# Merge, output projection and final norm in one stage over three pieces of tokens

## The chip, the cores and the metric

The kernel runs on one NeuronCore of a Trainium2 chip. The metric is the device time of one execution in microseconds (us). TensorE (PE) multiplies, VectorE (DVE), ScalarE (ACT) and GpSimd (POOL) do the elementwise work, and SyncE (SP) and ACT issue transfers, each on a queue of its own.

## What is computed

One layer of a hybrid decoder trunk, on 1024 prompt tokens and 8 sequences of 8 sample tokens (1088 tokens in all, D_MODEL = 2048), then a final RMSNorm. The change is in the last lines of the layer:

```python
z = rms_norm(h, norm_g) @ w_in          # all inputs of the branches, and gate_a, gate_b
ya = (y * silu(g_r)) @ w_proj_a         # y: RWKV-7 recurrence, 1024 wide
yb = (u * s * silu(g_g)) @ w_proj_b     # s: chunked spatial gating, 1024 wide
m = sigmoid(gate_a) * ya + sigmoid(gate_b) * yb
h = h + m @ w_out
out = rms_norm(h, final_norm_g)
```

## The kernel before

Features lie on the 128 partitions and tokens along the free dimension, so 2048 features are 16 tiles (KT = 16, KH = 8 for the 1024-wide inputs). The 1088 tokens are padded to TP = 1092, three blocks of 364 columns (NCH). The program is a row of stages (`phase_...`), each a block with one instruction stream per engine and a barrier of all engines at its end; a stage hands its result to the next through DRAM. `phase_in` writes z, `phase_rwkv` writes yT, `phase_sgu` writes sT; these three are untouched. The last three are:

- `phase_merge`: 32 groups, even ones for `w_proj_a` on yT and odd ones for `w_proj_b` on sT. A group is one output tile of 128 features over all tokens: 8 k-tiles. DVE multiplies the sums by the gate (L1500) and adds the two parts (L1506) into mT, which ACT stores.
- `phase_out`: 16 groups of 16 k-tiles on mT. DVE adds the residual (L1574), ACT squares it (L1542) and stores hT, POOL sums the squares over the features (L1559).
- `phase_final`: reads hT again; one matmul of the squares with a matrix of 1/2048 (L1615), square root on ACT (L1622), reciprocal on DVE (L1632), then 16 outputs (L1639), which ACT stores.

All products are made in 32 bits from halves: a weight w is split into wh (rounded to fp32r) and wl = w - wh, the other operand x into xh and xl, and three products are summed, wh xh + wh xl + wl xh. In `Gemm`, `load` (L152, on SP) brings a group's weights into one of two `raw` buffers, `split` (L157, L159, on DVE) makes wh and wl, `products` (L171, on PE) runs 3 products x 3 column blocks for each k-tile. `Operand.feed` (L1425, L1432, on ACT) brings x and makes xh, and DVE makes xl (L1445).

Each engine runs its stream in order. SP holds, for each group, a weight load that waits until wl of the group two before is made (`lo_ready`), and in the merge the gate's load:

```python
def load(self, sp, g, i, s):
    sp.wait_ge(self.lo_ready[s], i)
    sp.dma_start(self.raw[s][:, :], tile_of(self.wt, g)).then_inc(self.w_loaded[s], 16)
```

The stores of mT, hT and the output are in ACT's stream. The groups run in hardware loops of two groups (`in_slots`), one for each buffer.

Of the kernel before, what the change touches and what calls it, by code (L numbers as in the profile page):

```python
# [26 lines left out]
P = 128  # L27
D_MODEL, D_R, D_G = 2048, 1024, 1024
KT = D_MODEL // P
# [8 lines left out]
ZO = 4  # L38
# [1372 lines left out]
class Operand:  # L1411


    def __init__(self, nc, sc, tag, tiles, xh, xl, gm, ring):
        self.nc, self.tiles, self.xh, self.xl, self.gm = nc, tiles, xh, xl, gm
        self.ring = [sc.sb(f"{tag}_xs{n}", [P, TP]) for n in range(ring)]
        self.loaded = [sc.sem(f"{tag}_x_loaded{n}") for n in range(ring)]
        self.xh_ready, self.pad_ready = sc.sem(f"{tag}_xh_ready"), sc.sem(f"{tag}_pad_ready")

    def feed(self, act):  # L1420

        r, tiles = len(self.ring), self.tiles

        def load(n):
            act.dma_start(self.ring[n % r][:, 0:TOK], tiles[n]).then_inc(self.loaded[n % r], 16)  # L1425

        for n in range(r):
            load(n)
        act.wait_ge(self.pad_ready, r)
        for n in range(len(tiles)):  # L1430
            act.wait_ge(self.loaded[n % r], 16 * (n // r + 1))
            self.nc.scalar.activation(self.xh[:, n, :], self.ring[n % r][:, :], ACT.Copy).then_inc(self.xh_ready, 1)  # L1432
            if 1 <= n <= len(tiles) - r:
                act.wait_ge(self.gm.x_ready, n)
                load(n - 1 + r)

    def pad(self, engine):
        for b in self.ring:
            engine.memset(b[:, TOK:TP], 0.0).then_inc(self.pad_ready, 1)

    def split(self, dve, first, end):

        for n in range(first, end):
            dve.wait_ge(self.xh_ready, n + 1)
            dve.tensor_tensor(self.xl[:, n, :], self.ring[n % len(self.ring)][:, :], self.xh[:, n, :].bitcast(F32),  # L1445
                              SUB).then_inc(self.gm.x_ready, 1)


def phase_merge(nc, z, yT, sT, wt, mT):

    with ExitStack() as stack:
        sc = Scope(nc, stack)
        xh, xl = sc.sb("mg_xh", [P, KT, TP], F32R), sc.sb("mg_xl", [P, KT, TP], F32R)
        gm = Gemm(nc, sc, "mg", wt, KH, xh, xl, (0, KH))
        op = Operand(nc, sc, "mg", [d[n, :, 0:TOK] for d in (yT, sT) for n in range(KH)], xh, xl, gm, 4)
        gate = [sc.sb(f"mg_gate{s}", [P, TP]) for s in range(2)]
        part = [sc.sb(f"mg_part{s}", [P, TP]) for s in range(2)]
        mo = sc.sb("mg_out", [P, TP])
        gate_loaded = [sc.sem(f"mg_gate_loaded{s}") for s in range(2)]
        sig_ready, m_ready, stored = sc.sem("mg_sig_ready"), sc.sem("mg_m_ready"), sc.sem("mg_m_stored")  # L1460

        with nc.Block() as block:
            @block.sync
            def _(sp):
                def load(g, i, s):
                    gm.load(sp, g, i, s)
                    sp.wait_ge(gm.evacuated[s], i)
                    sp.dma_start(gate[s][:, :], tile_of(z, i + (T_GA, T_GB)[s])[:, ZO:ZW]).then_inc(gate_loaded[s], 16)

                in_slots(sp, 2 * KT, load)  # L1470

            @block.scalar
            def _(act):
                op.feed(act)

                def step(g, i, s):
                    act.wait_ge(gate_loaded[s], i * 16 + 16)
                    nc.scalar.activation(gate[s][:, :], gate[s][:, :], ACT.Sigmoid).then_inc(sig_ready, 1)
                    if s == 1:
                        act.wait_ge(m_ready, i + 1)  # L1480
                        act.dma_start(tile_of(mT, i), mo[:, :]).then_inc(stored, 16)

                in_slots(act, 2 * KT, step)
                act.wait_ge(stored, KT * 16)

            @block.gpsimd
            def _(pool):
                op.pad(pool)

            @block.vector  # L1490
            def _(dve):
                for s in range(2):
                    gm.split(dve, 0, s)
                    op.split(dve, s * KH, s * KH + KH)

                def evacuate(g, i, s):
                    dve.wait_ge(gm.group_done[s], i + 1)
                    dve.wait_ge(sig_ready, g + 1)
                    dve.wait_ge(m_ready, i)
                    dve.tensor_tensor(pieces(part[s][:, :]), gm.sums(s), pieces(gate[s][:, :]),  # L1500
                                      MUL).then_inc(gm.evacuated[s], 1)
                    if s == 1:
                        for n in range(2):
                            dve.wait_ge(gm.evacuated[n], i + 1)
                        dve.wait_ge(stored, i * 16)
                        dve.tensor_tensor(mo[:, :], part[0][:, :], part[1][:, :], ADD).then_inc(m_ready, 1)  # L1506

                evacuate_and_split(dve, gm, 2 * KT, evacuate)
# [209 lines left out]
```

## Time and profile before

| what | us |
|---|---|
| median of 3 runs (lowest, highest) | 4152.35 (4150.67, 4154.87) |
| span of the profiled execution | 4145.3 |
| PE busy in it | 3927.6 (95%) |
| DVE, ACT, POOL busy | 1452.6, 459.1, 421.4 |

The span is from the first to the last instruction in the trace of one execution; no other time of that execution is given, and the median of the runs lies 7.05 us above its span. A line of the page's groups reads: line, engine, operation, out<-in, shapes, count | busy us, mean ns of one | idle us of the engine before them, and what ended it. PEclk is the granted clock of PE, where 1.00 is 2.4 GHz and 0.50 is 1.2 GHz. PE is at 8 or 9 tenths nearly everywhere, with lower slices in the recurrence and around the last stages.

### The profile page before, as it was taken

The numbers are of one execution on the slowest core, as the hardware profiler recorded it, in microseconds if no ns is written. First come the engines' busy times: TensorE is split into PE (matmuls) and PEld (weight loads), VectorE is DVE, ScalarE is ACT, GpSimd is POOL, SyncE is SP. The second block draws the span as 40 slices with busy tenths as digits, with TensorE's granted clock in tenths as the row PEclk, the third lists the DMA queues.
The fourth block names the chain that finished last, engine by engine and source line by source line (L and its number), as shares of the span: only waits on it lengthen the run. The fifth ranks groups of instructions, "written<-read, shape, count | busy, mean of one in ns | idle before, by whom it ended". The sixth has DMA issues, their size and how long they took to land. (4 is left out here: it accounts for less than half of the span.)

```text
span 4145.3 us, 59925 instructions
## 1 busy us (share of the span) xinstructions
PE 3927.6 (95%) x26462; PEld 3802.6 (92%) x26462; DVE 1452.6 (35%) x1723; ACT 459.1 (11%) x655; POOL 421.4 (10%) x300
## 2 busy tenths in 40 slices
PE   8999999999999999999996999999996699979994
PEld 7999999999999999999995888888885599979994
DVE  5121122112112112112116776777753733341123
ACT  2000000000000000000002333333322410020000
POOL 0000000000000000000003333333323200002110
PEclk9999999999999999999998999999997799999997
DMA  4112112112111111111102111111114433343225
GB/s 158 63 65 75 62 62 78 62 62 77 63 62 74 66 62 69 71 62 68 72 32 60 27 28 25 25 28 28 28 35 164 158 127 110 116 171 108 84 73 210
DMA packets 153965, 318.17 MB, mean 77 GB/s; under 512 B 98928, under 2 KB 99200, under 8 KB 140032
## 3 DMA queue, kind: packets, MB, share of 16 engines
q1 hardware_dynamic: 108816, 206.91, 15.2%
q10 hardware_dynamic: 44464, 108.51, 7.0%
q8 instruction: 95, 1.56, 0.2%
q0 software_dynamic: 576, 1.08, 0.1%
q14 instruction: 14, 0.11, 0.0%
HBM read 227.51 MB, written 88.96 MB: 76 GB/s over the span
## 5 line engine op out<-in xcount | busy, mean ns | idle before, releaser
L171 PE MATMUL in_acc<-in_xh,in_wh 128*128 128x364 f32 x4272 | 948.7, 330 | 1.7 <-issue 1.7
L171 PE MATMUL in_acc<-in_xl,in_wh 128*128 128x364 f32 x4272 | 941.7, 328 | 0.0
L171 PE MATMUL in_acc<-in_xh,in_wl 128*128 128x364 f32 x4272 | 941.5, 328 | 0.0
L171 PEld LDWEIGHTS in_acc<-in_xh,in_wh 128*128 128x128 f32 x4272 | 744.0, 188 | 6.0 <-issue 2.5
L171 PEld LDWEIGHTS in_acc<-in_xl,in_wh 128*128 128x128 f32 x4272 | 742.5, 188 | 0.0
L171 PEld LDWEIGHTS in_acc<-in_xh,in_wl 128*128 128x128 f32 x4272 | 740.7, 188 | 0.0
L310 DVE TENSOR_TENSOR in_stage<-in_acc,in_rstd 128x1092 f32<-128x1092 f32 x89 | 115.3, 1296 | 1689.2 <-PE in_acc L171 1689.1
L517 ACT ACT_TABLE_LOAD x17 | 21.8, 1283 | 2129.5 <-DVE mix L502 2129.2
L1132 POOL MEMSET gn_eps<- 128x1 f32 x1 | 0.1, 98 | 2182.6 <-POOLq L126 2182.6
L159 DVE TENSOR_TENSOR in_wl<-in_raw,in_wh 128x2048 fp32r<-128x2048 f32 x89 | 204.0, 2292 | 3.0
L171 PE MATMUL out_acc<-out_xh,out_wh 128*128 128x364 f32 x768 | 171.6, 332 | 22.0 <-DVE out_xl L1445 20.4
L171 PE MATMUL mg_acc<-mg_xh,mg_wh 128*128 128x364 f32 x768 | 171.4, 331 | 21.1 <-DVE mg_xl L1445 18.8
L754 PEld LDWEIGHTS bank<-t,at 128*128 128x128 f32 x1312 | 156.4, 193 | 23.0 <-issue 14.8
L765 PE MATMUL bank<-tt,p 128*128 128x128 f32 x1312 | 172.0, 276 | 4.3 <-DVE p L774 4.3
L171 PE MATMUL mg_acc<-mg_xl,mg_wh 128*128 128x364 f32 x768 | 170.2, 330 | 0.0
L171 PE MATMUL out_acc<-out_xl,out_wh 128*128 128x364 f32 x768 | 170.2, 330 | 0.0
L171 PE MATMUL out_acc<-out_xh,out_wl 128*128 128x364 f32 x768 | 170.1, 330 | 0.0
L171 PE MATMUL mg_acc<-mg_xh,mg_wl 128*128 128x364 f32 x768 | 169.9, 329 | 0.0
L754 PE MATMUL bank<-t,at 128*128 128x128 f32 x1312 | 162.7, 277 | 4.0 <-ACT t L741 4.0
L765 PEld LDWEIGHTS bank<-tt,p 128*128 128x128 f32 x1312 | 158.2, 192 | 7.1 <-issue 5.8
L171 PEld LDWEIGHTS out_acc<-out_xh,out_wh 128*128 128x128 f32 x768 | 134.5, 190 | 23.8 <-issue 17.8
L171 PEld LDWEIGHTS mg_acc<-mg_xh,mg_wh 128*128 128x128 f32 x768 | 133.9, 189 | 23.3 <-issue 16.5
(220 smaller groups left out, 4160.3 us busy)
## 6 DMA issues: line engine op xcount, KB each, us to landing
in_raw<-in_w_in SPq DMA_DIRECT2D x89, 1024.0 KB, 4.8
z<-in_stage ACTq DMA_DIRECT2D x89, 548.0 KB, 2.7
mg_gate<-z SPq DMA_DIRECT2D x32, 546.0 KB, 3.6
mg_raw<-in_w_proj SPq DMA_DIRECT2D x32, 512.0 KB, 4.8
out_raw<-in_w_out SPq DMA_DIRECT2D x16, 1024.0 KB, 5.0
zin<-z SPq DMA_DIRECT2D x17, 812.5 KB, 5.5
mT<-mg_out ACTq DMA_DIRECT2D x16, 546.0 KB, 6.1
hT<-out_xs ACTq DMA_DIRECT2D x16, 546.0 KB, 3.4
```

The source lines that it names most:

```text
L159: dve.tensor_tensor(self.wl[s][:, :], self.raw[s][:, :], self.wh[s][:, :].bitcast(F32), SUB).then_inc(self.lo_ready[s], 1)
L171: mm = pe.matmul(self.acc[s][:, c, 0:NCH], w[s][:, k * P:(k + 1) * P], x[:, kx, c * NCH:(c + 1) * NCH], start=(k == 0 and w is self.wh and ...
L310: dve.tensor_tensor(pieces(stage[s][:, ZO:ZW]), gm.sums(s), pieces(rstd[:, :]), MUL).then_inc(gm.evacuated[s], 1)
L517: nc.scalar.activation(lr[0:HEAD, 0, :], mix[0:HEAD, T_LR, :], ACT.Tanh).then_inc(lr_ready, 1)
L754: mm = pe.matmul(by(LL[f], 4)[:, p % 4, :], at[:, p, :], t[:, p, :], start=True, stop=True)
L765: mm = pe.matmul(by(LT[f], 4)[:, p % 4, :], pl[n][:, p, :], pb(tt, c)[:, p, :], start=True, stop=True)
L1132: pool.memset(eps[:, :], GN_EPS).then_inc(filled, 1)
```

## The change

The three last stages become one, `phase_tail`. It goes over the tokens in three pieces (384, 384 and 320 columns). In each piece come 16 merge units and then 16 output units, 96 units u in all. A merge unit does both projections of one output tile (8 k-tiles each, in two PSUM banks), an output unit one tile of m @ w_out (16 k-tiles): each is 48 matmuls as wide as the piece. m goes straight into mh and ml in SBUF, h stays in SBUF, and the final norm of a piece is made in the next piece's merge units. All weights are loaded and split once in each piece, three times in all. The split's wh moves from DVE to ACT (`high`); wl stays on DVE (`low`). The x operand of the next piece is loaded and split in the output units. Stores of the output move from ACT's queue to SP's. All of it is written out without loops.

The new code, cut to its core (m_low is DVE's ml = mo - mh; the removed functions are printed above):

```diff
+class Tail:
...
+    PIECES = ((0, 384), (384, 384), (768, 320))
+    W = 384
...
+        self.raw = two("tl_raw", [P, KT * P])
+        self.wh, self.wl = two("tl_wh", [P, KT * P], F32R), two("tl_wl", [P, KT * P], F32R)
+        self.ring = [sc.sb(f"tl_ring{n}", [P, W]) for n in range(4)]
+        self.gate, self.part, self.mo = two("tl_gate", [P, 2, W]), two("tl_part", [P, 2, W]), two("tl_mo", [P, W])
+        self.xr, self.sq = two("tl_xr", [P, W]), two("tl_sq", [P, W])
+        self.h = sc.sb("tl_h", [P, KT, W])
+        self.ssq, self.rs = sc.sb("tl_ssq", [P, W]), sc.sb("tl_rs", [P, W])
+        self.o = [sc.sb(f"tl_o{n}", [P, W]) for n in range(4)]
...
+        self.acc = [[sc.ps(f"tl_acc{s}{j}", [P, 512]) for j in range(2)] for s in range(2)]
+        self.ms = sc.ps("tl_ms", [P, 512])
...
+def phase_tail(nc, z, yT, sT, w_proj, xT, w_out, final_g, outT):
...
+        piece = lambda u: u // (2 * KT)
+        is_out = lambda u: u % (2 * KT) >= KT
+        merge_of = lambda q, g: q * 2 * KT + g
+        out_of = lambda q, g: q * 2 * KT + KT + g
+        done = lambda q, g: q * KT + g + 1
+        width = lambda q: PIECES[q][1]
+        span = lambda q, at=0: slice(at + PIECES[q][0], at + PIECES[q][0] + PIECES[q][1])
...
+                def load(u):
+                    q, g, s = piece(u), u % KT, u % 2
+                    after(sp, tl.lo_ready, u - 1)
+                    if is_out(u):
+                        sp.dma_start(tl.raw[s][:, :], w_out[g]).then_inc(tl.w_loaded[s], 16)
+                        after(sp, tl.h_ready, done(q, g) - 2)
+                        sp.dma_start(tl.xr[s][:, 0:width(q)], xT[g, :, span(q)]).then_inc(tl.xr_loaded[s], 16)
+                    else:
+                        sp.dma_start(tl.raw[s][:, :].rearrange("p (j c) -> p j c", j=2),
+                                     w_proj[2 * g:2 * g + 2].rearrange("j p c -> p j c")).then_inc(tl.w_loaded[s], 16)
+                        after(sp, tl.part_ready, done(q, g) - 2)
+                        for j, tile in ((0, T_GA), (1, T_GB)):
+                            sp.dma_start(tl.gate[s][:, j, 0:width(q)], z[tile + g, :, span(q, ZO)]
+                                         ).then_inc(tl.gate_loaded[s], 16)
+
+                def store(q, n):
+                    sp.wait_ge(tl.o_ready, done(q, n))
+                    sp.dma_start(outT[n, :, span(q)], tl.o[n % 4][:, 0:width(q)]).then_inc(tl.stored[n % 4], 16)
+
+                sp.dma_start(tl.g_sb[:, :], final_g).then_inc(tl.g_loaded, 16)
+                for u in range(NU):
+                    load(u)
+                    if not is_out(u) and piece(u):
+                        if u % KT >= 4:
+                            store(piece(u) - 1, u % KT - 4)
+                    elif piece(u) and u % KT < 4:
+                        store(piece(u) - 1, u % KT + KT - 4)
...
+                def feed(q, n):
+                    i = q * KT + n
+                    if i >= 4:
+                        act.wait_ge(tl.x_ready, i - 3)
+                    act.dma_start(tl.ring[n % 4][:, 0:width(q)], (yT if n < KH else sT)[n % KH, :, span(q)]
+                                  ).then_inc(tl.x_loaded[n % 4], 16)
+                def x_high(q, n):
+                    i = q * KT + n
+                    act.wait_ge(tl.x_loaded[n % 4], 16 * (i // 4 + 1))
+                    after(act, tl.group_done, merge_of(q, 0) - KT)
+                    nc.scalar.activation(tl.xh[:, n, 0:width(q)], tl.ring[n % 4][:, 0:width(q)], ACT.Copy).then_inc(tl.xh_ready, 1)
+                def high(u):
+                    s = u % 2
+                    act.wait_ge(tl.w_loaded[s], 16 * (u // 2 + 1))
+                    after(act, tl.group_done, u - 1)
+                    nc.scalar.activation(tl.wh[s][:, :], tl.raw[s][:, :], ACT.Copy).then_inc(tl.hi_ready, 1)
+                def gates(u):
+                    q, g, s = piece(u), u % KT, u % 2
+                    act.wait_ge(tl.gate_loaded[s], 32 * ((q * KT + g) // 2 + 1))
+                    nc.scalar.activation(tl.gate[s][:, :, 0:width(q)], tl.gate[s][:, :, 0:width(q)],
+                                         ACT.Sigmoid).then_inc(tl.sig_ready, 1)
+                def m_high(u):
+                    q, g = piece(u), u % KT
+                    act.wait_ge(tl.m_ready, done(q, g))
+                    nc.scalar.activation(tl.mh[:, g, 0:width(q)], tl.mo[g % 2][:, 0:width(q)], ACT.Copy).then_inc(tl.mh_ready, 1)
+                def square(u):
+                    q, g = piece(u), u % KT
+                    act.wait_ge(tl.h_ready, done(q, g))
+                    after(act, tl.ssq_ready, done(q, g) - 2)
+                    nc.scalar.activation(tl.sq[g % 2][:, 0:width(q)], tl.h[:, g, 0:width(q)], ACT.Square).then_inc(tl.sq_ready, 1)
+                def root(q):
+                    w = slice(0, width(q))
+                    act.wait_ge(tl.ms_done, q + 1)
+                    nc.scalar.activation(tl.rs[:, w], tl.ms[:, w], ACT.Sqrt, bias=tl.eps[:, 0:1]).then_inc(tl.rt_ready, 1)
...
+                for u in range(NU):
+                    q, g = piece(u), u % KT
+                    if u + 2 < NU:
+                        if not is_out(u + 1):
+                            gates(u + 1)
+                        act.wait_ge(tl.group_done, u + 1)
+                        high(u + 2)
+                    (square if is_out(u) else m_high)(u)
+                    if is_out(u) and q + 1 < NP:
+                        if g == 0:
+                            for n in range(4):
+                                feed(q + 1, n)
+                        x_high(q + 1, g)
+                        if g + 4 < KT:
+                            feed(q + 1, g + 4)
+                    if not is_out(u) and q and g == 0:
+                        root(q - 1)
+                root(NP - 1)
...
+                def merge(u):
+                    q, g, s = piece(u), u % KT, u % 2
+                    w = slice(0, width(q))
+                    dve.wait_ge(tl.group_done, u + 1)
+                    dve.wait_ge(tl.sig_ready, done(q, g))
+                    dve.tensor_tensor(tl.part[s][:, 0, w], tl.acc[s][0][:, w], tl.gate[s][:, 0, w], MUL)
+                    dve.tensor_tensor(tl.part[s][:, 1, w], tl.acc[s][1][:, w], tl.gate[s][:, 1, w],
+                                      MUL).then_inc(tl.part_ready, 1)
+                    dve.wait_ge(tl.part_ready, done(q, g))
+                    after(dve, tl.mh_ready, done(q, g) - 2)
+                    dve.tensor_tensor(tl.mo[g % 2][:, w], tl.part[s][:, 0, w], tl.part[s][:, 1, w], ADD).then_inc(tl.m_ready, 1)
+                def m_low(u):
+                    q, g = piece(u), u % KT
+                    w = slice(0, width(q))
+                    dve.wait_ge(tl.mh_ready, done(q, g))
+                    dve.tensor_tensor(tl.ml[:, g, w], tl.mo[g % 2][:, w], tl.mh[:, g, w].bitcast(F32),
+                                      SUB).then_inc(tl.ml_ready, 1)
+                def residual(u):
+                    q, g, s = piece(u), u % KT, u % 2
+                    w = slice(0, width(q))
+                    dve.wait_ge(tl.group_done, u + 1)
+                    dve.wait_ge(tl.xr_loaded[s], 16 * ((q * KT + g) // 2 + 1))
+                    dve.tensor_tensor(tl.h[:, g, w], tl.acc[s][0][:, w], tl.xr[s][:, w], ADD).then_inc(tl.h_ready, 1)
+                def scale(q):
+                    w = slice(0, width(q))
+                    dve.wait_ge(tl.rt_ready, q + 1)
+                    dve.reciprocal(tl.rs[:, w], tl.rs[:, w]).then_inc(tl.rs_ready, 1)
+                def output(q, n):
+                    w = slice(0, width(q))
+                    dve.wait_ge(tl.rs_ready, q + 1)
+                    i = q * KT + n
+                    if i >= 4:
+                        dve.wait_ge(tl.stored[n % 4], i // 4 * 16)
+                    dve.scalar_tensor_tensor(tl.o[n % 4][:, w], tl.h[:, n, w], tl.g_sb[:, n:n + 1], tl.rs[:, w], MUL,
+                                             MUL).then_inc(tl.o_ready, 1)
...
+                for u in range(NU):
+                    q, g = piece(u), u % KT
+                    (residual if is_out(u) else merge)(u)
+                    if u + 2 < NU:
+                        low(u + 2)
+                    if is_out(u):
+                        if q + 1 < NP:
+                            x_low(q + 1, g)
+                    else:
+                        m_low(u)
+                        if q and g == 1:
+                            scale(q - 1)
+                        if q and g >= 2:
+                            output(q - 1, g - 2)
+                    if is_out(u) and q and g < 2:
+                        output(q - 1, KT - 2 + g)
+                scale(NP - 1)
+                for n in range(KT):
+                    output(NP - 1, n)
...
+                def products(u):
+                    q, g, s = piece(u), u % KT, u % 2
+                    w = slice(0, width(q))
+                    xh, xl = (tl.mh, tl.ml) if is_out(u) else (tl.xh, tl.xl)
+                    pe.wait_ge(tl.lo_ready, u + 1)
+                    after(pe, tl.h_ready, q * KT + (g - 1 if is_out(u) else 0))
+                    after(pe, tl.part_ready, q * KT + (KT if is_out(u) else g - 1))
+                    for k in range(KT):
+                        j = 0 if is_out(u) else k // KH
+                        if g == 0:
+                            pe.wait_ge(tl.ml_ready if is_out(u) else tl.x_ready, done(q, k))
+                        for wt, x in ((tl.wh, xh), (tl.wh, xl), (tl.wl, xh)):
+                            mm = pe.matmul(tl.acc[s][j][:, w], wt[s][:, k * P:(k + 1) * P], x[:, k, w],
+                                           start=(k % (KT if is_out(u) else KH) == 0 and wt is tl.wh and x is xh),
+                                           stop=(k % (KT if is_out(u) else KH) == (KT if is_out(u) else KH) - 1 and wt is tl.wl))
+                    mm.then_inc(tl.group_done, 1)
...
-    phase_merge(nc, z, yT, sT, a["w_proj"], mT)
-    phase_out(nc, a["xT"], mT, a["w_out"], hT, ssq)
-    phase_final(nc, hT, ssq, a["final_g"], a["outT"])
+    phase_tail(nc, z, yT, sT, a["w_proj"], a["xT"], a["w_out"], a["final_g"], a["outT"])
```

How instructions are ordered now, at the two places where it matters. First SP's stream in the middle of a stage. Before, in the merge's loop (mg_raw is the weights' buffer, mg_gate the gate's):

```order
L152 DMA mg_raw<-in_w_proj 128x1024
L1468 ISA
L1468 DMA mg_gate<-z 128x1092
L152 ISA
L152 DMA mg_raw<-in_w_proj 128x1024
L1468 ISA
L1468 DMA mg_gate<-z 128x1092
```

(ISA rows are waits on a loop's counter.) And now, at the end of the second piece's merge units and the beginning of its output units:

```order
L1487 DMA outT<-tl_o 128x384
L1478 DMA tl_raw<-in_w_proj 128x2x1024
L1482 DMA tl_gate<-z 128x384 x2
L1487 DMA outT<-tl_o 128x384
L1474 DMA tl_raw<-in_w_out 128x2048
L1476 DMA tl_xr<-in_xT 128x384
L1487 DMA outT<-tl_o 128x384
L1474 DMA tl_raw<-in_w_out 128x2048
L1476 DMA tl_xr<-in_xT 128x384
L1487 DMA outT<-tl_o 128x384
```

A store of an output tile (L1487) stands between one unit's weight load and the next one's, in merge units 4 to 15 and output units 0 to 3 of the second and the third piece.

Second DVE's stream. Before, in the merge's loop:

```order
L1500 TENSOR_TENSOR mg_part<-mg_acc,mg_gate 128x1092
L155 ISA
L157 CAST mg_wh<-mg_raw 128x1024
L158 REGISTER_ALU
L159 TENSOR_TENSOR mg_wl<-mg_raw,mg_wh 128x1024
```

And now, one merge unit of the second piece and the start of the next:

```order
L1617 TENSOR_TENSOR tl_mo<-tl_part 128x384
L1598 TENSOR_TENSOR tl_wl<-tl_raw,tl_wh 128x2048
L1623 TENSOR_TENSOR tl_ml<-tl_mo,tl_mh 128x384
L1644 SCALAR_TENSOR_TENSOR tl_o<-tl_h,tl_g,tl_rs 128x384
L1612 TENSOR_TENSOR tl_part<-tl_acc,tl_gate 128x384
L1613 TENSOR_TENSOR tl_part<-tl_acc,tl_gate 128x384
```

The output tile (L1644) of unit u stands behind `low(u + 2)` (L1598).

## Rows read from the trace of the kernel before

**Rows 1.** The page's head: busy time and share of each engine.

```profile
span 4145.3 us, 59925 instructions
PE 3927.6 (95%) x26462; PEld 3802.6 (92%) x26462; DVE 1452.6 (35%) x1723; ACT 459.1 (11%) x655; POOL 421.4 (10%) x300
```

**Rows 2.** Windows, last stages: us; busy PE, PEld, DVE, ACT, POOL; PEclk, DMA share, GB/s.

```profile
3274.84:3683.77 408.93, 388.20 (x2304) 385.83 (x2304) 141.21 (x128) 54.81 (x49) 0.20 (x4) 0.98 0.37 129
3683.77:4096.32 412.55, 388.23 (x2304) 386.43 (x2304) 96.31 (x64) 35.83 (x32) 69.83 (x21) 0.97 0.31 107
4096.32:4145.30 48.98, 3.77 (x6) 1.85 (x6) 28.08 (x17) 2.46 (x2) 0.24 (x2) 0.53 0.95 376
```

**Rows 3.** Windows: three stretches of 10 us, and the steady part of the output stage.

```profile
3270.00:3280.00 10.00, 0.00 (x0) 0.00 (x0) 0.41 (x1) 0.00 (x0) 0.20 (x4) 0.55 0.64 221
...
3690.00:3700.00 10.00, 5.35 (x24) 5.38 (x25) 8.36 (x6) 4.45 (x4) 0.00 (x0) 0.62 1.02 417
...
3720.00:3730.00 10.00, 7.86 (x44) 7.11 (x44) 8.54 (x7) 3.31 (x3) 0.00 (x0) 1.00 0.37 106
3750.00:4070.00 320.00, 320.00 (x1923) 320.00 (x1922) 62.69 (x40) 15.75 (x14) 61.60 (x14) 1.00 0.25 85
```

**Rows 4.** Groups of DVE, ACT and POOL in the last stages: busy us, mean ns.

```profile
L1559 POOL TENSOR_TENSOR out_ssq<-out_ssq,out_xs 128x1092 f32<-128x1092 f32 x16 | 68.7, 4294 | 338.9 <-ACT out_xs L1542 338.9
...
L159 DVE TENSOR_TENSOR mg_wl<-mg_raw,mg_wh 128x1024 fp32r<-128x1024 f32 x32 | 39.2, 1226 | 1.1
L159 DVE TENSOR_TENSOR out_wl<-out_raw,out_wh 128x2048 fp32r<-128x2048 f32 x16 | 36.7, 2292 | 0.5
...
L1639 DVE SCALAR_TENSOR_TENSOR fin_o<-fin_h,fin_g,fin_rs 128x1092 f32<-128x1092 f32 x16 | 21.1, 1354 | 5.6 <-DMA outT<-fin_o 5.6
...
L1432 ACT ACTIVATE mg_xh<-mg_xs 128x1092 fp32r<-128x1092 f32 x16 | 17.9, 1116 | 26.6 <-DMA mg_xs<-yT 20.2 <-DMA mg_xs<-sT 5.0 <-DVE mg_xl L1445 1.4
...
L1327 ACT ACTIVATE sgu_vt<-sgu_mean 128x512 f32<-128x512 f32 x16 | 9.3, 590 | 12.1 <-PE sgu_mean L1388 12.1
...
L1632 DVE RECIPROCAL fin_rs<-fin_rs 128x1092 f32<-128x1092 f32 x1 | 7.0, 6978 | 18.0 <-ACT fin_rs L1622 18.0
```

**Rows 5.** Transfers: the page's issues (KB each, median us to landing).

```profile
in_raw<-in_w_in SPq DMA_DIRECT2D x89, 1024.0 KB, 4.8
z<-in_stage ACTq DMA_DIRECT2D x89, 548.0 KB, 2.7
...
out_raw<-in_w_out SPq DMA_DIRECT2D x16, 1024.0 KB, 5.0
```

**Rows 6.** Timeline of the output stage's start: start us, us, engine, instruction.

```profile
3683.77 10.05 SPq L152 DMA_DIRECT2D out_raw<-in_w_out  x3
...
3689.74 1.23 DVE L157 CAST out_wh<-out_raw 128x2048 fp32r<-128x2048 f32 x1 [9.91 <-DMA out_raw<-in_w_out]
...
3695.70 1.11 PE L171 MATMUL out_acc<-out_xl,out_wh 128*128 128x364 f32 x3
...
3696.61 1.11 PE L171 MATMUL out_acc<-out_xh,out_wl 128*128 128x364 f32 x3
```

**Rows 7.** Timeline between two output groups: ACT's DMA issue and its neighbours.

```profile
3897.27 0.36 ACTq L1543 DMA_DIRECT2D hT<-out_xs  x1
```

**Rows 8.** Timeline from the last product on: DVE, ACT, POOL, the final matmul, the table load.

```profile
4087.41 1.30 DVE L1574 TENSOR_TENSOR out_xs<-out_acc,out_xs 128x1092 f32<-128x1092 f32 x1 [22.69 <-PE out_acc L171]
4088.82 1.11 ACT L1542 ACTIVATE out_xs<-out_xs 128x1092 f32<-128x1092 f32 x1 [22.87 <-DVE out_xs L1574]
...
4100.34 3.77 PE L1615 MATMUL fin_ms<-fin_ssq,fin_ones 128*128 128x364 f32 x6 [12.97 <-DMA fin_g<-in_final_g]
...
4104.19 1.28 ACT L1622 ACT_TABLE_LOAD   x1 [14.26 <-PE fin_ms L1615]
```

More of the change, by code:

```diff
@@ L1408, in _ @@
                     mm.then_inc(mix_done, 1)
[L1411 to L1446, printed above, removed]
@@ L1472, in _ @@
             @block.scalar
             def _(act):
[L1474 to L1483, printed above, removed]
@@ new lines, in root @@
+                def root(q):
+                    w = slice(0, width(q))
+                    act.wait_ge(tl.ms_done, q + 1)
+                    nc.scalar.activation(tl.rs[:, w], tl.ms[:, w], ACT.Sqrt, bias=tl.eps[:, 0:1]).then_inc(tl.rt_ready, 1)
+                for n in range(4):
+                    feed(0, n)
+                act.wait_ge(tl.const_ready, 2)
+                high(0)
+                for n in range(KT):
+                    x_high(0, n)
+                    if n + 4 < KT:
+                        feed(0, n + 4)
+                    if n == KH - 1:
+                        high(1)
@@ new lines, in _ @@
+                gates(0)
+                for u in range(NU):
[8 more added lines that the diff above has]
+                        if g == 0:
+                            for n in range(4):
+                                feed(q + 1, n)
[4 more added lines that the diff above has]
+                        root(q - 1)
@@ L1490, in _ @@
+                root(NP - 1)
             @block.vector
             def _(dve):
[L1492 to L1506, printed above, removed]
@@ L1508, in _, with low, x_low @@
-                evacuate_and_split(dve, gm, 2 * KT, evacuate)
+                def low(u):
+                    s = u % 2
+                    dve.wait_ge(tl.hi_ready, u + 1)
+                    dve.tensor_tensor(tl.wl[s][:, :], tl.raw[s][:, :], tl.wh[s][:, :].bitcast(F32), SUB).then_inc(tl.lo_ready, 1)
+                def x_low(q, n):
+                    w = slice(0, width(q))
+                    dve.wait_ge(tl.xh_ready, done(q, n))
+                    dve.tensor_tensor(tl.xl[:, n, w], tl.ring[n % 4][:, w], tl.xh[:, n, w].bitcast(F32),
+                                      SUB).then_inc(tl.x_ready, 1)
@@ new lines, in _ @@
+                dve.wait_ge(tl.g_loaded, 16)
+                low(0)
+                for n in range(KT):
+                    x_low(0, n)
+                    if n == KH - 1:
+                        low(1)
+                for u in range(NU):
[6 more added lines that the diff above has]
+                            x_low(q + 1, g)
+                    else:
+                        m_low(u)
[5 more added lines that the diff above has]
+                        output(q - 1, KT - 2 + g)
@@ L1510, in _ @@
+                scale(NP - 1)
+                for n in range(KT):
+                    output(NP - 1, n)
             @block.tensor
             def _(pe):
[L1512 to L1580 removed]
@@ new lines, in mean_square @@
+                def mean_square(q):
+                    w = slice(0, width(q))
+                    pe.wait_ge(tl.ssq_ready, done(q, KT - 1))
+                    pe.matmul(tl.ms[:, w], tl.ones[:, :], tl.ssq[:, w], start=True, stop=True).then_inc(tl.ms_done, 1)
+                pe.wait_ge(tl.const_ready, 2)
+                for u in range(NU):
+                    products(u)
+                    if not is_out(u) and piece(u) and u % KT == 0:
+                        mean_square(piece(u) - 1)
@@ L1643 @@
+                mean_square(NP - 1)
 OUTPUTS = {
```

164 lines of the change are left out of this document (37 added, 127 removed).

## The prediction

> **What bounds the kernel now.** I read the page's head first. PE is busy 95% of the span and no other engine is above 35% [rows 1], so on the whole PE sets the time. What the last three stages are worth is read from windows that begin at their barriers [rows 2]: 408.93, 412.55 and 48.98 us, 870.5 together. PE's own work in them follows from a steady stretch: 320 us full of 1923 matmuls at clock 1.00 [rows 3], so a 364-column matmul takes 166.4 ns, and the 2304 of each stage 383.4 us. The rest, 870.5 - 2 x 383.4 = 103.7 us, is what can be gained at most: about 25 us at the merge (loading x, barrier), about 29 at the output stage (loading mT, the clock at 0.62 in its start [rows 3], barrier) and 49 for the final stage, where PE has 3.77 us of work [rows 2].
>
> **What goes and what comes, part by part.** Handing values over costs about 0.1 us: the residual ends at 4088.71, ACT begins on it at 4088.82 [rows 8].
>
> 1. *The products.* There are 4608 matmuls before and after: 96 units x 48. Of a matmul's 166.4 ns, 364 columns at 2.4 GHz are 151.7. Whether the other 14.7 are fixed or grow with width hardly matters, as 384 + 384 + 320 = 1088 columns replace 1092. Fixed, a matmul takes 174.7 ns (384) or 148.0 (320); proportional, 175.5 or 146.3. A unit is then 48 times that: 8.4 or 7.1 us. Sum: 32 x (8.39 + 8.39 + 7.10) = **764 us**.
>
> 2. *The weights' chain, and whether it stays hidden.* Weights are now loaded three times, 96 MB against 32. Bandwidth is not short: 1.4 MB per unit of 8.4 us is 170 GB/s, and 417 GB/s was moved at a stage's start [rows 3]. What matters is order. For a merge unit, SP issues load(u) and then store(g - 4), which waits for an output tile. That tile is DVE's last work in its turn for unit u - 2, behind low(u). And low(u) needs high(u), which needs the very load that SP has just issued. So from merge unit 4 on, raw(u + 1) can't be issued before low(u) is done: the two raw buffers are worth one. The period of this ring:
>  - the 1 MB load, from issue to landing: 5.0 [rows 5]; ends 4.8 (the other 1 MB row there) and 6.0 (issued 3683.77, used 3689.74, with four x tiles beside it [rows 6]);
>  - high, ACT on 2048 columns, not in the trace: 1116 ns for 1092 and 590 for 512 [rows 4]. The line through both gives 1.98, in proportion to width it is 2.09, and 1.9 is the least I would give it. I take 2.0;
>  - low: 2.29 [rows 4]; m_high (0.5 on ACT) lies beside it;
>  - m_low on 384: the rows of 1024 and 2048 columns, 1226 and 2292 ns, give 1.04 ns a column and 0.16 fixed [rows 4], so 0.56;
>  - the output tile: 1354 ns at 1092 with the same slope gives 0.62;
>  - issuing the store: 0.35 [rows 7]; handoffs 0.3 in all.
>
>  Sum: 5.0 + 2.0 + 2.3 + 0.56 + 0.62 + 0.35 + 0.3 = **11.1 us** against units of 8.4 and 7.1. PE must wait. It isn't in the ring, so each such unit costs 11.1 in place of 8.4 (second piece) or 7.1 (third). The ring runs where stores stand between loads: merge units 4 to 15 and output units 0 to 3, 16 per piece. Cost: 16 x 2.7 + 16 x 4.0 = **107 us**, less about 5 for the lead that loads have when a ring begins. In the first piece and in output units 4 to 15 SP waits only for buffers: high + low take 4.3 us after the unit two before ends, inside 8.4 or 7.1, and the load is issued a unit ahead. There the chain costs nothing.
>
> 3. *The start.* raw(0) lands at 6.0 [rows 6], high 2.0, low 2.3, x_low 0.56, handoffs: x tile 0 is ready at 11.2. ACT then waits for x_low before it may issue the next x load, so a tile takes x_high 0.5 + x_low 0.56 + issue 0.35 + handoffs 0.2 = 1.6. Twelve tiles 19.2, three more without a load 1.7, and high(1) with low(1) put in after the eighth tile 4.3: x tile 15 at 36.4, first unit done at 36.9. Less its own 8.4: **28.5 us**.
>
> 4. *Piece ends.* Five times PE waits for the last unit's parts (2 x 0.56 + handoffs, 1.3, three times) or the residual (0.56 + handoffs, 0.8, twice): **5 us**. The third piece's products and the mean square need nothing more: ml of tile 15 is done some 5 us into the output unit whose k = 15 comes at 7.
>
> 5. *The end.* After the last product, on 320 columns: residual 0.5, square 0.5, POOL 4294 x 320/1092 = 1.3, fp32 matmul 3.77/3 x 320/364 = 1.1, table load 1.28 [rows 4, 8], root 0.5, reciprocal 6978 x 320/1092 = 2.0, handoffs 0.7: 8. Then 16 output tiles through four buffers; a buffer comes back after its tile 0.55, issue 0.35 and landing. A 160 KB store isn't in the trace; the nearest write of 548 KB lands in 2.7 [rows 5]. Three rounds of 3.7, then four tiles and the last landing, 5.2: **24 us** in all.
>
> 6. *Taken away:* stores and reloads of mT and hT, the barriers, half of DVE's split. All inside the 870.5 that the new stage replaces, so not counted again. What the clock gave away at cold starts goes with them. The instructions stand written out now, some 9,000 on PE, where loops of two groups ran before; no row prices their fetching. I take nothing, since PE's steady stretch [rows 3] has no gap between one turn of the loop and the next; a gain there is thus excluded, and a cost would show as issue time.
>
> **Sum:** 764 + 107 - 5 + 28.5 + 5 + 24 = 923.5 us against 870.5, so +53 us. On the median of the runs, 4152.35 + 53 = **4205 us**. In the profiled execution the same difference makes a span of 4198.
>
> **The rivals.**
>
> *The ring does not bite* (faster). This is what the change would give with stores out of the weights' way: 923.5 - 102 = 821.5, 49 us faster, **4103**. For it: without stores every chain is shorter than a unit, and DVE and ACT have less than 5 us of work in each. Against: SP runs in order, and the wait stands there in its stream. The point of balance is a loss of 49 us in the ring: 32 P - 16 x 15.5 - 5 = 49 gives P = 9.4, that is a 1 MB load in 3.3 us, and no row is under 4.8. Chance 0.06; between this and my case, within 0.2% of no change (such a difference, 8 us, is about what a measurement of this kernel can tell): 0.03.
>
> *Loads slow down* (slower still). Weight, gate, x and output transfers share the DMA engines. Were every load in the ring as slow as the 6.0 at a stage's start [rows 6], the ring would be 12.1, which adds 32 us: **4237**. Against: 1.5 MB in 11 us is a third of what was moved in that stretch. Chance 0.1.
>
> *The clock falls in the ring.* In the third piece PE would work 7.1 of 11.1 us and wait 4. The clock is 0.55 in a stretch of 10 us without a matmul at one stage's start, 0.62 in one with 5.35 us of them at the other's, and 1.00 in one with 7.86 us [rows 3]. At half the clock three matmuls of 364 take 0.91 us (starts 3695.70 and 3696.61 [rows 6]), so one of 320 takes 267 ns and a unit 12.8, more than the ring's 11.1. It would cost at most 16 x 1.7 = 27 us: **4232**. Against: PE would then be busy throughout, which is what raised the clock at every stage start. Chance 0.07. The Trainium skill, "TensorE: Matmul & The Clock Gate", section "Why this matters for your kernels", speaks against such a pattern: it says that an idle gap between bursts of matmuls sends the clock back to half. By that rule the time would be this rival's; the row with 2.1 us idle in 10 at clock 1.00 speaks for the forecast, but no row of before has a repeated gap of 4 us.
>
> **How the numbers follow.** My case 0.74, the four others 0.06, 0.03, 0.1 and 0.07. Slower by over 0.2%: 0.74 + 0.17 = 0.91; within: 0.03; faster: 0.06. The range: with all favourable ends (load 4.8, high 1.9, handoffs 0.1) the ring is 10.6 and costs 91, the start 24, the end 19, the piece ends 4: 764 + 91 - 5 + 24 + 4 + 19 = 897, +26, or 4179. With the unfavourable ones (load 6.0, high 2.1) it is 12.2 and costs 142, start 34, end 28, piece ends 7: 970, +99, or 4252. I take 4177 to 4245, which holds both slower rivals.
>
> **What would show it.** In the changed kernel's trace: one stage of about 923 us; PE back to back at about 8.4 us per unit in the first piece; from merge unit 5 of the second piece a period of about 11.1 us in both remaining pieces, with SP waiting for tl_o and PE for tl_wl; ACT's wh waiting for the DMA of tl_raw; a first product at about 11 us and a slow first unit; about 24 us after the last product. Merge units of the last pieces at 8.4 and 7.1 us would make the prediction wrong as a whole; a period other than 11.1 with the same waits would make it wrong in size, by 32 us for each us.

## The result, and the profile after

| | us | ratio to before (95% interval) |
|---|---|---|
| before, median of 4 runs | 4153.61 (4150.67 to 4155.79) | |
| after, median of 4 runs | 4199.65 (4197.19 to 4200.3) | 1.0109 (1.0094 to 1.0123) |
| forecast | 4205 (4177 to 4245) | |

The change made the kernel slower by 46 us, which is 1.1%. Its profiled execution has a span of 4195.5 us against 4145.3. First the head of its page, and the end chain by line:

```profile
span 4195.5 us, 60125 instructions
...
PE 3958.3 (94%) x26462; PEld 3822.3 (91%) x26462; DVE 1604.4 (38%) x1949; ACT 654.5 (16%) x869; POOL 475.5 (11%) x323
...
PE 11%; issue 4%; DMA 3%; ACT 2%; DVE 1%; SPq 0%; ACTq 0%; POOLq 0%; POOL 0%; DVEq 0%
```

Against [rows 1] PE is busy 31 us longer with the same 26462 matmuls, though the pieces have four columns fewer in sum: the granted clock of the new stage is below 1.00 for a part of it (0.94, 0.96 and 0.92 in the rows below). DVE and ACT have 152 and 195 us more, most of which is the weights' split made three times; both are still far from full. The chain that ended last covers about the new stage, 22% of the span. Only half of it, 11%, is on PE; transfers, ACT and DVE have 6% together.

Where the time is, is read from windows over the new stage, cut near the ends of the pieces (where DVE begins the split for the third unit of the next one) and at the last residual. The columns are those of [rows 2].

```profile
3277.66:3585.33 307.67, 288.45 (x1595) 281.54 (x1596) 149.82 (x149) 111.18 (x119) 43.01 (x18) 0.94 0.52 174
3585.33:3895.13 309.80, 281.32 (x1542) 276.12 (x1541) 143.43 (x145) 95.52 (x100) 42.79 (x16) 0.96 0.46 158
3895.13:4177.02 281.89, 239.52 (x1479) 235.16 (x1477) 113.54 (x123) 79.03 (x77) 37.23 (x15) 0.92 0.43 145
4177.02:4195.50 18.48, 0.81 (x2) 0.30 (x2) 10.77 (x18) 2.28 (x3) 0.86 (x1) 0.60 0.41 142
```

The stage takes 917.84 us; the three of before took 870.5 [rows 2]. The other 3 us of the 50 between the spans lie ahead of it: it begins at 3277.66, before at 3274.84. In the ten further kernels with this stage it began anywhere from 3272.70 to 3280.02, with the same code in front, so this part is scatter. The third piece is 64 columns narrower than the second and yet only 28 us shorter; at full pace 32 units would make it 41.

One turn in the second piece's merge units, from the timelines of DVE, SP and ACT:

```profile
3658.14 2.29 DVE L1598 TENSOR_TENSOR tl_wl<-tl_raw,tl_wh 128x2048 fp32r<-128x2048 f32 x1 [6.81 <-ACT tl_wh L1539]
3660.35 0.55 DVE L1623 TENSOR_TENSOR tl_ml<-tl_mo,tl_mh 128x384 fp32r<-128x384 f32 x1
3660.82 0.61 DVE L1644 SCALAR_TENSOR_TENSOR tl_o<-tl_h,tl_g,tl_rs 128x384 f32<-128x384 f32 x1
...
3669.11 2.29 DVE L1598 TENSOR_TENSOR tl_wl<-tl_raw,tl_wh 128x2048 fp32r<-128x2048 f32 x1 [6.15 <-ACT tl_wh L1539]
```

```profile
3661.46 0.34 SPq L1487 DMA_DIRECT2D outT<-tl_o  x1
3661.85 0.43 SPq L1478 DMA_DIRECT2D tl_raw<-in_w_proj  x1
```

```profile
3667.15 1.92 ACT L1539 ACTIVATE tl_wh<-tl_raw 128x2048 fp32r<-128x2048 f32 x1 [7.90 <-issue]
```

This is the ring of the prediction, step by step: low at 3658.14, output tile at 3660.82, SP's store at 3661.46 as soon as the tile is there, the next weight load right behind it at 3661.85, high on those weights at 3667.15, low again at 3669.11. Period 10.97 us. The label "issue" on ACT's idle time shows a limit of the page: what ended it was the load, 5.3 us after it was issued. PE shows the same thing from its side: 62.4 us of its idle time were ended by `tl_wl`, and its first matmul of this unit comes after 3.00 us without one:

```profile
3660.49 0.44 PE L1687 MATMUL tl_acc<-tl_xh,tl_wh 128*128 128x384 f32 x1 [3.00 <-DVE tl_wl L1598]
```

### The profile page after: what moved, and what is told of

Same layout as the page of the kernel before. It is cut to its first block and busy times, and to the rows that moved or that the text cites. A ratio compares the mean times of both kernels' runs of the same rounds, so it can differ in the third digit from the quotient of the medians.

```text
span 4195.5 us, 60125 instructions
## 1 busy us (share of the span) xinstructions
PE 3958.3 (94%) x26462; PEld 3822.3 (91%) x26462; DVE 1604.4 (38%) x1949; ACT 654.5 (16%) x869; POOL 475.5 (11%) x323
## 5 line engine op out<-in xcount | busy, mean ns | idle before, releaser
L1687 PE MATMUL tl_acc<-tl_xh,tl_wh 128*128 128x384 f32 (+1 forms) x768 | 267.1, 348 | 73.4 <-DVE tl_wl L1598 47.5
L1598 DVE TENSOR_TENSOR tl_wl<-tl_raw,tl_wh 128x2048 fp32r<-128x2048 f32 x96 | 220.1, 2293 | 300.3 <-ACT tl_wh L1539 300.3
L1687 PE MATMUL tl_acc<-tl_mh,tl_wh 128*128 128x384 f32 (+1 forms) x768 | 255.6, 333 | 23.7 <-DVE tl_wl L1598 14.9
L1539 ACT ACTIVATE tl_wh<-tl_raw 128x2048 fp32r<-128x2048 f32 x96 | 184.1, 1918 | 569.5 <-PE tl_acc L1687 226.9
L1687 PE MATMUL tl_acc<-tl_xl,tl_wh 128*128 128x384 f32 (+1 forms) x768 | 261.7, 341 | 0.0
L1687 PE MATMUL tl_acc<-tl_xh,tl_wl 128*128 128x384 f32 (+1 forms) x768 | 261.6, 341 | 0.0
L1687 PE MATMUL tl_acc<-tl_ml,tl_wh 128*128 128x384 f32 (+1 forms) x768 | 254.3, 331 | 0.0
L1687 PE MATMUL tl_acc<-tl_mh,tl_wl 128*128 128x384 f32 (+1 forms) x768 | 254.2, 331 | 0.0
L1687 PEld LDWEIGHTS tl_acc<-tl_xh,tl_wh 128*128 128x128 f32 x768 | 153.6, 200 | 86.5 <-DVE tl_wl L1598 53.6
L1687 PEld LDWEIGHTS tl_acc<-tl_mh,tl_wh 128*128 128x128 f32 x768 | 147.8, 192 | 26.7 <-DVE tl_wl L1598 16.7
```

The source lines that it names most:

```text
L1539: nc.scalar.activation(tl.wh[s][:, :], tl.raw[s][:, :], ACT.Copy).then_inc(tl.hi_ready, 1)
L1598: dve.tensor_tensor(tl.wl[s][:, :], tl.raw[s][:, :], tl.wh[s][:, :].bitcast(F32), SUB).then_inc(tl.lo_ready, 1)
L1687: mm = pe.matmul(tl.acc[s][j][:, w], wt[s][:, k * P:(k + 1) * P], x[:, k, w], start=(k % (KT if is_out(u) else KH) == 0 and wt is tl.wh an ...
```

## The experiments

All are edits of the changed kernel. Times are medians of four runs, the ratio is to the kernel before on the same chip.

| kernel | us | ratio (95% interval) | stage in its trace, us |
|---|---|---|---|
| changed | 4199.65 | 1.0109 (1.0094 to 1.0123) | 917.8 |
| stores one unit later | 4095.87 | 0.9863 (0.9847 to 0.988) | 818.6 |
| output tile ahead of low | 4092.88 | 0.9858 (0.9842 to 0.9875) | 813.8 |
| ring, two more DVE operations | 4222.36 | 1.0169 (1.0152 to 1.0186) | 943.4 |
| stores later, two more DVE operations | 4101.54 | 0.988 (0.9863 to 0.9896) | 821.7 |
| ring, 384 KB more per load | 4247.08 | 1.0227 (1.021 to 1.0244) | 965.6 |
| stores later, 384 KB more per load | 4105.6 | 0.9886 (0.987 to 0.9903) | 825.7 |
| ring, x loads issued a turn later | 4185.54 | 1.0082 (1.0065 to 1.0099) | 906.9 |
| stores later, x loads issued a turn later | 4088.56 | 0.9848 (0.9831 to 0.9864) | 809.0 |
| output ahead, start reordered | 4087.8 | 0.9846 (0.9829 to 0.9862) | 807.1 |
| both cuts, start reordered | 4084.99 | 0.9841 (0.9825 to 0.9858) | 806.9 |

### Cutting the ring on SP

```diff
-                        if u % KT >= 4:
-                            store(piece(u) - 1, u % KT - 4)
-                    elif piece(u) and u % KT < 4:
-                        store(piece(u) - 1, u % KT + KT - 4)
+                        if u % KT >= 5:
+                            store(piece(u) - 1, u % KT - 5)
+                    elif piece(u) and u % KT < 5:
+                        store(piece(u) - 1, u % KT + KT - 5)
```

> The only edit is that SP issues each output store one unit later (five units behind instead of four), so that the store it waits for before the next weight load is one whose tile stands behind low(u - 1) and not behind low(u). Ring theory: merge units of the second and third piece go from 10.8-11 us to 8.3 and 7.0, the stage from 917.8 to about 816, the time from 4199.65 to about 4097 (4090 to 4108), faster than before by some 55. Bandwidth rival (three times the weights, the load itself is late): no change, 4200. Clock rival (the units are long because PE runs at half its clock): no change or part of it, above 4150.

Measured 4095.87. Windows of its trace, second and third piece:

```profile
3584.00:3852.00 268.00, 265.99 (x1540) 265.14 (x1540) 144.70 (x145) 96.40 (x100) 42.79 (x16) 1.00 0.54 182
3852.00:4076.00 224.00, 219.75 (x1480) 218.17 (x1478) 113.88 (x123) 79.66 (x78) 37.25 (x15) 0.99 0.55 183
```

The second piece falls from 309.8 to 268 us and the third from 281.9 to 224, which is 100 us together, with the same work on every engine; transfers run at a higher rate, 182 and 183 GB/s in place of 158 and 145. This speaks against the bandwidth rival by itself. Merge units of the second piece now follow each other at PE's pace, 8.32 us:

```profile
3641.94 0.56 DVE L1617 TENSOR_TENSOR tl_mo<-tl_part 128x384 f32<-128x384 f32 x1
3650.26 0.56 DVE L1617 TENSOR_TENSOR tl_mo<-tl_part 128x384 f32<-128x384 f32 x1
3658.58 0.56 DVE L1617 TENSOR_TENSOR tl_mo<-tl_part 128x384 f32<-128x384 f32 x1
```

### Cutting it on DVE

```diff
                     (residual if is_out(u) else merge)(u)
+                    if not is_out(u) and q and g >= 2:
+                        output(q - 1, g - 2)
+                    if is_out(u) and q and g < 2:
+                        output(q - 1, KT - 2 + g)
                     if u + 2 < NU:
                         low(u + 2)
...
-                        if q and g >= 2:
-                            output(q - 1, g - 2)
-                    if is_out(u) and q and g < 2:
-                        output(q - 1, KT - 2 + g)
```

> The same ring cut at another place: SP's stream is that of the changed kernel, but DVE makes the output tile before low(u + 2) and not behind it. Ring theory: the store no longer depends on the weights just requested, so about the same as with later stores, 4097 (4090 to 4112). If the late stores had helped for another reason (less traffic at the same moment, a gap in SP's queue), this one would stay at 4200.

Measured 4092.88. SP's stream is untouched, and the store still stands between two loads; it only waits for something that is ready early. From its timelines:

```profile
3658.57 0.61 DVE L1644 SCALAR_TENSOR_TENSOR tl_o<-tl_h,tl_g,tl_rs 128x384 f32<-128x384 f32 x1
3660.14 2.29 DVE L1598 TENSOR_TENSOR tl_wl<-tl_raw,tl_wh 128x2048 fp32r<-128x2048 f32 x1 [0.97 <-ACT tl_wh L1539]
```

```profile
3659.20 0.34 SPq L1487 DMA_DIRECT2D outT<-tl_o  x1
3659.59 0.43 SPq L1478 DMA_DIRECT2D tl_raw<-in_w_proj  x1
```

The next load is issued at 3659.59, before low at 3660.14, where the changed kernel has it 3.7 us behind low's start. Two edits in different streams, with one link of the chain in common, give the same 104 and 107 us: the store's dependence on low is shown to be the cause.

### Lengthening the ring

```diff
+                    if q < NP - 1:
+                        for r in range(2):
+                            after(dve, tl.pad_ready, 2 * i + r)
+                            dve.tensor_tensor(tl.pad[:, :], tl.h[:, n, :], tl.rs[:, :], MUL).then_inc(tl.pad_ready, 1)
```

> Two DVE operations of 0.56 us each, with a handoff between them, are added ahead of each of the 32 output tiles of the first two pieces, into a tile that nobody reads. Ring theory: they lie in the ring, 1.2 us on each of 32 turns, so 38 us more, 4238 (4230 to 4245). If PE, its clock or the transfers set the pace there, DVE has room (4.7 us of work in 11) and nothing changes, 4200.

> The same two DVE operations, together with the stores one unit later. Ring theory: without the ring DVE has 5 us of work in a unit of 8.3 or 7.0, so the additions cost nothing, within 4 us of the kernel with later stores alone. If DVE's load as such costs time, the same 38 us more as in the changed kernel.

Measured 4222.36 (+23) in the ring and 4101.54 (+6) without it. The direction is as expected, but 4222 lies below the range of 4230 to 4245, and the size is three fifths of the 38 us. A part of this is read from the trace: the two operations put the output tile back by 1.06 us and not by 1.2,

```profile
3667.05 1.14 DVE L1646 TENSOR_TENSOR tl_pad<-tl_h,tl_rs 128x384 f32<-128x384 f32 x2
3668.11 0.61 DVE L1649 SCALAR_TENSOR_TENSOR tl_o<-tl_h,tl_g,tl_rs 128x384 f32<-128x384 f32 x1
```

and the stage grew by 25.6 us, 0.8 per turn of 32. The whole 1.06 arrives at the load: from the start of low to the issue of the next weight load it is 4.77 us in place of 3.71 (means of ten merge turns of the second piece). But from there to the start of high on these weights it is 5.3 in place of 5.4 us in these turns, and 5.2 in place of 5.6 in the third piece's. Why the loads are used sooner was not tested; turns of the changed kernel vary from 10.6 to 12.8 us. Without the ring the six us are somewhat more than the 4 that were allowed; 3.2 of them lie in the third piece, where a longer ring is left (see *A longer ring* below).

```diff
                     after(sp, tl.lo_ready, u - 1)
+                    after(sp, tl.pad_loaded, 16 * u)
+                    sp.dma_start(tl.pad[:, :], w_proj[g, :, 0:768]).then_inc(tl.pad_loaded, 16)
```

> Stores one unit later, and SP issues in front of each of the 96 weight loads a further load of 384 KB into a buffer that nobody reads (36 MB more, 37% on top of the weights). If the traffic of three passes over the weights is hidden behind PE once the ring is cut, little changes: output units none, merge units, where loads are nearest to being late, up to 0.3 us each, so 4096 to 4110. If transfers are what bounds the stage, each unit grows by what the load takes, 0.9 us and more, 96 times: over 4180.

> The same further load in the changed kernel with its ring. There it lies on the path: 384 KB at the 400 GB/s of a loaded stretch is about 1.0 us, and its issue 0.35, on each of 32 turns: 43 us more, 4243 (4225 to 4255). If the ring is not what paces these units, the change is that of the kernel with later stores, 0 to 14 us.

Measured 4105.6 (+10) and 4247.08 (+47). So 37% more traffic beside each weight load, in every unit, costs 10 us where loads are issued ahead; 2.5 of them are in the start and 4.3 in the third piece's units. The same transfers cost 47 where a load is on the path: there a turn is about 1.3 us longer, 0.6 of it ahead of the weight load's issue and 0.7 behind it. Traffic is nearly hidden once the loads are ahead. That the tripled weights cost nothing at all is not shown.

### The start

```diff
-                    if n + 4 < KT:
-                        feed(0, n + 4)
+                    if n and n + 3 < KT:
+                        feed(0, n + 3)
```

> The changed kernel with its ring, and at the stage's start ACT issues the load of x tile n + 3 behind x_high(n), one turn later than load n + 4 behind x_high(n) asked for, so that its wait is for the x_low of the turn before. By the start's term of the prediction (a tile in 1.6 us because ACT stands waiting for x_low) a tile should take x_high 0.53 + issue 0.35 and a handoff, about 1.0, unless the load's landing of about 3.5 us over three tiles in flight (1.2 us each) sets it: 12 x 0.4 = 5 us less, 4195. Rival: the first units wait for weights anyway and the gain is lost, 4200.

> Stores one unit later and this start together. If the ring and the start are separate terms, they add: 4095.9 - 5 = 4091. If the start's gain was only visible or only hidden beside the ring, the two differences do not agree.

Measured 4185.54 (-14) and 4088.56 (-7). In the traces the first unit's sums are read by DVE at 31.9 us of the stage with the ring and 32.5 without, against 37.0 and 37.4: 5 us, as expected, in both. So the start's term adds to the ring's, and the rival that the gain is lost is out. The stages are shorter by 10.9 and 9.6, so about 5 us more went elsewhere. With the ring they went in its 32 turns, 5.4 us together, where high began on the weights 0.1 to 0.2 us sooner after the load's issue; without it 3.9 went in the third piece's units. Whether the new start did this or it is scatter between executions is not shown. What sets a tile now, from the timelines of SP and ACT with the ring:

```profile
3287.11 0.38 SPq L1478 DMA_DIRECT2D tl_raw<-in_w_proj  x1
...
3287.58 0.33 ACTq L1525 DMA_DIRECT2D tl_ring<-yT  x1
...
3292.60 0.52 ACT L1532 ACTIVATE tl_xh<-tl_ring 128x384 fp32r<-128x384 f32 x1 [3.63 <-DMA tl_ring<-yT]
```

The fifth x tile is issued at 3287.58, right behind a full weight load, and used 5.0 us later; ACT is idle for 3.63 us before it.

> Output tile ahead of low(u + 2), and a start in another order: three x tiles are split before the weights of unit 0 (which land later than the x tiles), the weights of unit 1 only after the twelfth x tile. Start theory: the first unit ends at about 27 us of the stage instead of 37, so 4092.9 - 10 = 4083. Rival: the loads of x share the transfers with the 2 MB of weights at that moment and the tiles come no earlier, 4088 to 4093.

> The same with the stores one unit later as well. If either cut of the ring is enough, both together give nothing more: the time of the run before within 4 us. If a part of the ring's loss is still in each (merge units of the third piece at 7.4 us in place of 7.0), up to 6 us less.

```diff
-                high(0)
                 for n in range(KT):
                     x_high(0, n)
-                    if n + 4 < KT:
-                        feed(0, n + 4)
-                    if n == KH - 1:
+                    if n and n + 3 < KT:
+                        feed(0, n + 3)
+                    if n == 2:
+                        high(0)
+                    if n == 11:
+                        high(1)
```

(DVE's low is moved alike. The x loads are issued a turn later here too, as in the pair before.) Measured 4087.8 and 4084.99. In the first of the two the first unit ends at 30.0 us, against 36.6 with the output tile ahead alone, but not at 27, so this expectation was too good by 3: an x tile issued at 3285.18 is used at 3290.13,

```profile
3284.71 0.38 SPq L1478 DMA_DIRECT2D tl_raw<-in_w_proj  x1
...
3285.18 0.33 ACTq L1525 DMA_DIRECT2D tl_ring<-yT  x1
...
3290.13 0.53 ACT L1532 ACTIVATE tl_xh<-tl_ring 128x384 fp32r<-128x384 f32 x1 [3.28 <-DMA tl_ring<-yT]
```

behind the 1 MB load of unit 2, which making low(0) earlier has set off at 3284.71. This is what the rival's mechanism, shared transfers, would look like; it was not tested by itself. Both cuts together, with this start, differ from one cut by less than the runs scatter. The last kernel has the lowest median, 68 us faster than before and 115 faster than the change.

## Why the prediction was right, and where its terms were off

The direction, the cause and its size were forecast: 53 us slower, of which 46 came. The time was 5 us above the measured one. That closeness is in part luck, since terms that were too high by 12 us stand against others that were too low by 6.

- *The ring (P = 11.1 us, 107 - 5 us).* Right. A turn of 10.97 us, made of 2.21 (low to ml), 0.47, 0.64, 0.39, 5.30 (load) and 1.96 (high), against 2.3, 0.56, 0.62, 0.35, 5.0 and 2.0 with 0.3 for handoffs. The mean over all 16 turns is 11.2 us in the second piece and 11.1 in the third. The stage with later stores is 99 us shorter, against 102 forecast. The load is the term with the most spread; its landing has a median of 5.2 and a range of 4.8 to 9.0 over the 96.
- *The products (764 us).* 6 too high. Output units follow each other at 8.32 and 7.04 us, 173.3 and 146.7 ns a matmul, so 757.8. Of the two cases the fixed share is the right one, but it is 13.3 ns at both widths and not the 14.7 read at 364 columns (14.9 by the spacing of the output groups of before, 23.99 us for 144 matmuls).
- *The start (28.5 us).* The first unit's sums are read at 37.0 of the stage; less 8.3, 28.7. The tile of 1.6 us is 1.53 in the trace:

```profile
3289.35 0.52 ACT L1532 ACTIVATE tl_xh<-tl_ring 128x384 fp32r<-128x384 f32 x1 [2.87 <-DVE tl_xl L1603]
...
3290.88 0.53 ACT L1532 ACTIVATE tl_xh<-tl_ring 128x384 fp32r<-128x384 f32 x1 [1.01 <-DVE tl_xl L1603]
...
3292.41 0.53 ACT L1532 ACTIVATE tl_xh<-tl_ring 128x384 fp32r<-128x384 f32 x1 [1.00 <-DVE tl_xl L1603]
```

- *The end (24 us).* 5.5 too high; it is 18.5. Two of its terms were mis-sized. The landing of a 160 KB store was put at the 2.7 of a 548 KB one [rows 5]: it lands in 1.8, so a round of four tiles takes 2.5 us and not 3.7, 3.7 less in three rounds. And from the last product to the first output tile it is 5.6 us and not 8: the table load of 1.28 was counted on the path, but ACT has it at 4178.04, beside POOL's last add and PE's matmul, and these two take 0.86 and 0.81 in place of 1.3 and 1.1. From the trace's issues (KB each, median us to landing) and the timelines of DVE, ACT and PE:

```profile
outT<-tl_o SPq DMA_DIRECT2D x16, 160.0 KB, 1.8
```

```profile
4178.04 1.28 ACT L1561 ACT_TABLE_LOAD   x1
4179.01 0.81 PE L1695 MATMUL tl_ms<-tl_ssq,tl_ones 128*128 128x320 f32 x2 [2.02 <-POOL tl_ssq L1516]
...
4182.60 1.94 DVE L1644 SCALAR_TENSOR_TENSOR tl_o<-tl_h,tl_g,tl_rs 128x320 f32<-128x320 f32 x4
...
4185.09 2.04 DVE L1644 SCALAR_TENSOR_TENSOR tl_o<-tl_h,tl_g,tl_rs 128x320 f32<-128x320 f32 x4 [0.55 <-DMA outT<-tl_o]
```

- *Instructions written out (nothing).* PE's idle time under "issue" is 2.6 us in the whole stage; right.
- *The sum.* 917.8 against 923.5. Products and end give 11.7 less. That leaves 6 us which the ring and the piece ends took more than I gave them. By the starts of PE's units the ring's stretches, with the two middles of pieces in them, hold 108.2 us over PE's pace, against 102 and 2.6; the other three piece ends hold 4.6 against 2.9 (the five as priced add to 5.5, which I wrote as 5).
- *A longer ring, which the prediction did not have.* With the stores later the third piece's merge units still take 7.23 us in place of 7.04. The gate's load stands between two weight loads too, and waits for DVE's parts of the unit two before, which stand behind a low. From the timelines of DVE, SP and ACT in that kernel:

```profile
3876.77 2.29 DVE L1598 TENSOR_TENSOR tl_wl<-tl_raw,tl_wh 128x2048 fp32r<-128x2048 f32 x1 [3.49 <-ACT tl_wh L1539]
3880.31 0.48 DVE L1613 TENSOR_TENSOR tl_part<-tl_acc,tl_gate 128x320 f32<-128x320 f32 x1
...
3891.53 2.29 DVE L1598 TENSOR_TENSOR tl_wl<-tl_raw,tl_wh 128x2048 fp32r<-128x2048 f32 x1 [3.17 <-ACT tl_wh L1539]
```

```profile
3880.82 1.11 SPq L1482 DMA_DIRECT2D tl_gate<-z  x2
...
3882.45 0.43 SPq L1478 DMA_DIRECT2D tl_raw<-in_w_proj  x1
```

```profile
3889.58 1.91 ACT L1539 ACTIVATE tl_wh<-tl_raw 128x2048 fp32r<-128x2048 f32 x1 [4.46 <-DMA tl_raw<-in_w_proj]
```

 From low to the low of two units later it is 14.76 us, more than two units of 7.04 and less than two of 8.32, so only the third piece shows it. No edit cut this ring, so its cost is not shown by itself; but the two added DVE operations lie in it once in two units, and with them these merge units take 7.75 us: 0.52 more, half of 1.06.
- *The rival without a ring (4103).* Not what happened, but its time was tested: 4095.87 and 4092.88, lower by 7 and 10 us, where products and end were 12 too high.
- *Slower loads.* Landings in the ring had a median of 5.2, not 6.0. Added traffic made the ring's turns longer, as this rival said of a slower load.
- *The falling clock.* Its mechanism showed, its price hardly did. In stretches of the ring the mean granted clock was 0.91 in the second piece and 0.85 in the third, so stretches at 1.2 GHz occurred. But the turns are as long in the third piece as in the second, not the 12.8 of a unit at half the clock, and their parts add up without PE. In the ring PE had to wait ahead of each unit but the one behind the first output unit of each piece (which took 10.2 and 9.8 us, at mean clocks of 0.84 and 0.70, in place of 8.3 and 7.0), and the unit next to that waits for low again. Only behind the third piece's last turn is there a unit of 8.7 in place of 7.0, at 0.86; so the clock cost about 2 us.

```profile
3640.00:3700.00 60.00, 48.32 (x250) 46.73 (x249) 24.56 (x32) 15.31 (x15) 0.00 (x0) 0.91 0.45 156
4020.00:4070.00 50.00, 37.30 (x211) 36.09 (x211) 20.68 (x25) 12.62 (x12) 2.21 (x1) 0.85 0.36 122
```

 The Trainium skill ("TensorE: Matmul & The Clock Gate", section "Why this matters for your kernels") says that an idle gap between bursts of matmuls brings the clock back to half. The trace agrees in the direction: with PE idle for up to 4.6 us between units the mean clock is 0.96 and 0.92 over the two pieces, and with the stores later it is 1.00 and 0.99. That it costs time hardly followed here, because PE had slack in nearly every turn.

## What to carry to other kernels

Before you count bandwidth or engine time for a prefetch, write down what stands between two loads in the issuing queue, and what each of these waits for: one store that waits for work behind the load just issued turns two buffers into one. The sum of the steps once round such a ring is the period, and each engine's busy share tells nothing of it. The new stage as a whole was worth 57 to 60 us here as soon as that store waited for something already done; what keeping m and h on chip gave of this was not measured by itself.

When one ring is cut, look for the next longer one: here the gate's load, which only the narrowest piece was fast enough to show.

## What the runs showed of the hardware that I had not expected

- A matmul of 384 or 320 columns takes its columns at 2.4 GHz plus 13.3 ns, one of 364 columns plus 14.7 to 14.9 ns [rows 3]. Why the third width pays more was not tried.
- POOL's sum of squares, which I put at 1.3 us for 320 columns in proportion to width, takes 0.86 us at the end, where DVE is idle, and 2.63 beside a `low` on DVE. Before the change the last of these adds took 2.48 us, against the mean of 4.29 [rows 4]. Only the one at the end is on the path.

```profile
4165.38 2.63 POOL L1516 TENSOR_TENSOR tl_ssq<-tl_ssq,tl_sq 128x320 f32<-128x320 f32 x1 [3.71 <-ACT tl_sq L1556]
...
4178.10 0.86 POOL L1516 TENSOR_TENSOR tl_ssq<-tl_ssq,tl_sq 128x320 f32<-128x320 f32 x1 [6.16 <-ACT tl_sq L1556]
```

- It goes the other way too. x_low on 384 columns takes 0.55 to 0.74 us where POOL is mostly idle, and 1.37 in all 15 cases where one of POOL's adds runs beside most of it; `low` takes 2.29 either way. That the overlap is the cause was not tested by an edit.

```profile
3501.67 2.70 POOL L1516 TENSOR_TENSOR tl_ssq<-tl_ssq,tl_sq 128x384 f32<-128x384 f32 x1 [5.62 <-ACT tl_sq L1556]
...
3503.42 1.37 DVE L1603 TENSOR_TENSOR tl_xl<-tl_ring,tl_xh 128x384 fp32r<-128x384 f32 x1
```
